# A hybrid decoder step on one core: sampling attention over the memory in one pass, the recurrent unit inside the input product, and dilated keys ahead of values

### What does this kernel compute?

```python
# even layer: retention || dilated attention;  odd layer: sparse attention || RG-LRU
# then in each layer, for every token, attention over a memory:
def mem_attend(xn, k, v, w_q, q_g, w_o):          # k, v: 256 rows, 4 heads of 128
    q = rmsnorm((xn @ w_q).reshape(n, t, H_MEM, HEAD_DIM), q_g) * HEAD_DIM ** -0.5
    s = jnp.einsum('nthd,nmhd->nhtm', q, k)
    o = jnp.einsum('nhtm,nmhd->nthd', jax.nn.softmax(s, axis=-1), v)
    return o.reshape(n, t, -1) @ w_o
# odd layer: cq, 12 key and value tiles, gates, lx, ly = split(xn @ w_in)
def rglru(xb, h0, ...):                            # xb = lx, 8 blocks of 128
    xc = conv_b + sum(xin[:, j:j + t] * conv_w[j] for j in range(4))
    r, i = sigmoid(xc_blocks @ w_a + b_a), sigmoid(xc_blocks @ w_i + b_i)
    a = exp(-8 * r * softplus(-lam))
    b = sqrt(1 - a * a) * (i * xc)                 # h_t = a_t h_(t-1) + b_t
# output of the odd mixer: concat(sparse attention, gelu(ly) * h) @ w_out
```

### What does the change do?

It does four things. (1) `mdec_*` handles all eight sequences in one pass: queries stand in 32 columns a head with zeros for the other sequences, so scores of all accumulate in one bank, a head in each strip of 32 partitions; the turned probabilities go back into zeroed columns (`m_pz`), and the outputs accumulate likewise. Four sequences' K and V go to the ring, four to SPARE. (2) The odd input product takes its tiles in a new order (gates, lx, ly, then queries, keys and values), and the recurrence, the gates and the preparation run between its tiles. (3) The dilated keys go through the ring alone, the values through SPARE. (4) POOL loads the recurrence's tables before the product's tiles, and sends the gates before lx.

```diff
+OD_ORDER = [GT] + list(range(LX, LX + 8)) + list(range(LY, LY + 8)) + list(range(LX))
-            s.dil_first = ring.segment(4)
-            s.dil_seg = ring.segment(8 * (NB - 1), (1,) * 8)
-            s.dil_last = ring.segment(4)
+            s.dil_seg = ring.segment(SLOTS * NB)
...
-            s.lru_seg = ring.segment(1)
-            s.mdec_seg = ring.segment(NB, (2,) * SLOTS)
+            s.mdec_seg = ring.segment(SLOTS, (2,) * SLOTS)
# dil_pe, outputs: V from SPARE
-                        pe.wait_ge(ring_full[seg.slot(j0 + m // 5)], seg.arrived(j0 + m // 5, r))
+                        pe.wait_ge(spare_full[m // 5], b * 16 + 16)
# memory
+        def mdec_pe(pe, layer):
+            pe.wait_ge(sem("mdec_q"), layer + 1)
+            for b in range(NB):
+                unit, full, arrived = mem_unit(layer, b)
+                pe.wait_ge(full, arrived)
+                for h in range(HM):
+                    at_ = b * HM * NS + h * NS
+                    mm = pe.matmul(PS[h * NS:(h + 1) * NS, 4, 0:NM], m_qb[:, at_:at_ + NS], unit[:, h * NM:(h + 1) * NM], start=(b == 0), stop=(b == NB - 1))
+            mm.then_inc(sem("mdec_sc"), 1)
+            pe.wait_ge(sem("mdec_exp"), layer + 1)
+            for i in range(2):
+                mm = pe.transpose(PS[:, 5, i * P:(i + 1) * P], m_p[:, i * P:(i + 1) * P], IDENT)
...
+            for b in range(NB):
...
+                for i in range(2):
+                    for h in range(HM):
+                        mm = pe.matmul(PS[h * NS:(h + 1) * NS, 6, 0:P], m_pz[:, at_:at_ + NS], V[:, i, h, :], ...)
+                if b < SLOTS:
+                    mm.then_inc(ring_used, 1)
...
+        def mdec_room(dve, chain):
+            dve.memset(m_qb, 0.0)
+            chain(dve.memset(m_pz, 0.0))
# odd product
+        QSLOT = list(range(24, 37)) + [36]
+        def odd_pe(pe, w, groups):
+            for u in range(w.n):
+                unit_pe(pe, w, u, 0, XH, XL, T, groups)
+                if u == 1:
...
+                    mm.then_inc(sem("gate_rows"), 1)
+                if u >= 3 and u % 2 == 1 and u < 3 + 2 * H:
+                    h = (u - 3) // 2
+                    pe.wait_ge(sem("lru_xc"), h + 1)
+                    if h:
+                        pe.wait_ge(sem("lru_sig"), h)
+                    pe.matmul(PS[:, 4, 0:LW], l_w[:, h * P:(h + 1) * P], l_xc, start=True, stop=True)
+                    pe.matmul(PS[:, 5, 0:LW], l_w[:, (H + h) * P:(H + h + 1) * P], l_xc, start=True, stop=True).then_inc(sem("lru_mm"), 1)
+                for p in range(14):
+                    if QSLOT[p] == u:
...
+                        if p > 1:
+                            pe.wait_ge(sem("mix_prep"), MIXED + p - 1)
+                        pe.wait_ge(sem("mix_sq"), MIXED + p + 1)
+                        pe.matmul(PS[:, 4 + p % 2, 0:T], q_rot[QRUN[p]], BIG[:, QTILES[p], :], start=True, stop=True).then_inc(sem("mix_rot"), 1)
+                        pe.matmul(PS[:, 6 + p % 2, 0:T], ONES, q_sq[p % 2], start=True, stop=True).then_inc(sem("mix_sum"), 1)
+        # odd_act: per tile the split of unit u + 2, then: u=1 Abs, Exp, gates' Exp; odd u 3..17 two sigmoids;
+        # u=18 Exp, 19 Tanh, 20 Ln, 21 Exp, 22 Gelu (all heads), 23 Sqrt; from 23 squares, Ln and Exp of the preparation
+        # odd_dve: per tile the copy out and the split of unit u + 2, then: u=1 log_rates; even u 2..16 convolved;
+        # odd u 3..17 gated; u=22 to 25 wide products and zeros; u=26, 27 half a scan each; 28, 29 outputs; from 24 prepared
# SP
+                    after_tiles(sp, s.w_in)
+                    def dil_values(b):
+                        for j in range(SLOTS):
+                            if not isinstance(b, int) or b:
+                                sp.wait_ge(spare_used, b * SLOTS + (j - SLOTS + 1))
+                            sp.dma_start(SPARE[:, j, 0:5 * 256], one(a["dil_v"], b * SLOTS + j)).then_inc(spare_full[j], 16)
+                    dil_keys(0)
+                    dil_values(0)
+                    dil_keys(1)
+                    with sp.Fori(0, NB - 2) as b:
+                        dil_keys(b + 2)
+                        dil_values(b + 1)
+                    dil_values(NB - 1)
...
+                for b in range(NB):
+                    unit, full, _ = mem_unit(layer, b)
+                    if b < SLOTS:
+                        sp.wait_ge(ring_used, s.mdec_seg.may_fill(b))
+                    if b == SLOTS:
+                        after_tiles(sp, s.w_q)
+                    sp.dma_start(unit[:, 0:1024], a["mem_k"][layer * NB + b]).then_inc(full, 16)
+                    sp.dma_start(unit[:, 1024:2048], a["mem_v"][layer * NB + b]).then_inc(full, 16)
# POOL
-            after_tiles(pool, od.w_in)
+            pool.wait_ge(x_lo, 25)
             pool.dma_start(l_par, a["lru_par"]).then_inc(tables_in, 16)
+            pool.dma_start(l_w, a["lru_w"]).then_inc(tables_in, 16)
             pool.wait_ge(sem("gates"), 1)
...
+            after_tiles(pool, od.w_in)
+            pool.dma_start(o["lx"], BIG[:, LX:LX + H, :]).then_inc(outs_out, 16)
+            pool.wait_ge(sem("lru_done"), 1)
+            pool.dma_start(o["lru_h"], l_r[:, :, :]).then_inc(outs_out, 16)
+            pool.wait_ge(outs_out, out_value["lru"])
+            pool.dma_start(ODT[:, 0:N_PWT], a["nsa_tab"]).then_inc(tables_in, 16)
+            pool.dma_start(ODT[:, N_PWT:N_END], a["pw"]).then_inc(tables_in, 16)
+            after_odd(pool)
```

More of the change, by code:

```diff
@@ L379, in build @@
         SPARE = at("spare", [P, SLOTS, SLOT], ZW)
+        spare_full, spare_used = [sem(f"spare_full{i}") for i in range(SLOTS)], sem("spare_used")
         MX = BIG[:, 16:16 + KT, 0:NM]
@@ new lines, in mem_unit, with mdec_act @@
+        def mem_unit(layer, b):
+            if b < SLOTS:
+                seg = layers[layer].mdec_seg
+                return slot(seg, b), ring_full[seg.slot(b)], seg.arrived(b)
+            taken = 16 * NB + 32 + (0 if layer == 0 else 32 + nsd_spare(b - SLOTS))
+            return SPARE[:, b - SLOTS, :], spare_full[b - SLOTS], taken
+        def mdec_act(act, layer):
+            act.wait_ge(sem("mdec_nm"), layer + 1)
+            act.activation(m_p, PS[:, 4, 0:NM], ACT.Exp, bias=u_nm, accum_out=u_l).then_inc(sem("mdec_exp"), 1)
@@ L1493, in lru_dve @@
+                chain(dve.tensor_copy(xs[:, :, 3:7], BIG[:, LX + h, TP:T].rearrange("p (b t) -> p b t", t=TS)))
+                cw = [l_par[:, L_CW + h * 4 + j:L_CW + h * 4 + j + 1] for j in range(4)]
+                chain(dve.tensor_scalar(l_xc, l_xin[:, 0:LW], cw[0], l_par[:, L_CB + h:L_CB + h + 1], ALU.mult, ALU.add))
                 for j in range(1, 4):
-                    ins = dve.scalar_tensor_tensor(out=l_xc, in0=l_xin[:, j:j + LW], scalar=row(l_par, h * 4 + (L_CW + j), 1), in1=l_xc,
-                                                   op0=ALU.mult, op1=ALU.add)
+                    ins = dve.scalar_tensor_tensor(out=l_xc, in0=l_xin[:, j:j + LW], scalar=cw[j], in1=l_xc, op0=ALU.mult, op1=ALU.add)
@@ new lines, in prepared @@
+            def prepared(p):
+                tile = BIG[:, QTILES[p], :]
+                dve.wait_ge(sem("mix_rot"), MIXED + p + 1)
+                dve.tensor_tensor(q_t2, PS[:, 4 + p % 2, 0:T], SIND[:, 0:T], ALU.mult)
+                chain(dve.scalar_tensor_tensor(out=q_t1, in0=tile, scalar=GAIN[:, QGAIN[p]:QGAIN[p] + 1], in1=COSD[:, 0:T], op0=ALU.mult, op1=ALU.mult))
+                chain(dve.tensor_tensor(tile, q_t1, q_t2, ALU.add))
+                dve.wait_ge(sem("mix_rstd"), MIXED + p + 1)
+                dve.tensor_tensor(tile, tile, q_rs[p % 2], ALU.mult).then_inc(sem("mix_prep"), 1)
@@ L2057, in _ @@
                 after_att(pe, s.matt)
-                mdec_pe(pe, s.mdec, s.mdec_seg)
-                pe.wait_ge(sem("mdec_done"), s.mdec.end)
+                mdec_pe(pe, layer)
+                pe.wait_ge(sem("mdec_done"), layer + 1)
                 lin_pe(pe, s.w_o, groups(1))
@@ L2109, in _ @@
                 after_att(act, s.matt)
-                mdec_act(act, s.mdec)
-                act.wait_ge(sem("mdec_done"), s.mdec.end)
+                mdec_act(act, layer)
+                act.wait_ge(sem("mdec_done"), layer + 1)
                 split_act(act, groups(1), T)
```

438 lines of the change are left out of this document (225 added, 213 removed).

### What did one profiled run look like?

How to read it: one execution, slowest core, us unless ns; L and a number is a source line. 1 busy time by engine, 2 the same in 40 slices (tenths; PEclk the granted TensorE clock), 3 DMA queues, 4 the chain that set the end, 5 groups by cost and what they waited for, 6 DMA issues and landing times.

```text
span 3670.3 us, 63061 instructions
## 1 busy us (share of the span) xinstructions
PE 3272.1 (89%) x23462; PEld 3054.3 (83%) x23462; DVE 1828.0 (50%) x2932; ACT 1365.5 (37%) x1923; POOL 55.5 (2%) x102
## 2 busy tenths in 40 slices
PE   8999986897899999999999825569878999999998
PEld 7999973796699999999999813349767999999998
DVE  4444642454465655565654345435445545454453
ACT  4344750344343333333343233224434333333332
POOL 0000000000000000000000001000000000000000
PEclk9999998997799999999999958869977999999999
DMA  5444439642355555464544302065324444444442
GB/s 208 149 139 146 143 124 331 240 150 82 120 178 186 180 175 192 165 206 165 185 157 161 134 18 99 26 205 182 126 82 149 161 160 160 162 160 166 161 163 106
DMA packets 100099, 568.99 MB, mean 155 GB/s; under 512 B 12098, under 2 KB 13250, under 8 KB 46002
## 3 DMA queue, kind: packets, MB, share of 16 engines
q1 hardware_dynamic: 87842, 521.07, 41.3%
q0 software_dynamic: 8720, 37.94, 3.1%
q10 hardware_dynamic: 3456, 8.91, 0.7%
HBM read 552.10 MB, written 15.76 MB: 155 GB/s over the span
## 4 chain that ended last, share of the span: by engine, by line
PE 85%; DVE 4%; ACT 4%; DMA 3%; issue 2%; SPq 1%; DVEq 0%; ACTq 0%; POOL 0%; POOLq 0%
PE ps L566 25%; PE ps L567 24%; PE ps L573 24%; DMA ring<-in_dil_v 1%; PE ps L1366 1%; PE ps L1379 1%; PE ps L767 1%; PE ps L489 1%; DMA ring<-in_dil_k 1%; PE ps L1138 1%; ACT arena L1601 0%; PE ps L1254 0%; PE ps L1237 0%; PE ps L1767 0%; PE ps L977 0%
## 5 line engine op out<-in xcount | busy, mean ns | idle before, releaser
L566 PE MATMUL ps<-x_hi,w_hi 128*128 128x288 f32 (+1 forms) x4560 | 1259.1, 301 | 32.0 <-DVE x_lo L528 20.3
L567 PE MATMUL ps<-x_lo,w_hi 128*128 128x288 f32 (+1 forms) x4560 | 1245.4, 299 | 0.0
L541 ACT ACTIVATE w_hi<-ring 128x1024 fp32r<-128x1024 f32 (+1 forms) x842 | 858.2, 1039 | 958.6 <-PE ps L573 949.0
L549 DVE TENSOR_TENSOR w_lo<-ring,w_hi 128x1024 fp32r<-128x1024 f32 (+1 forms) x842 | 975.3, 1199 | 49.4 <-ACT w_hi L541 49.4
L566 PEld LDWEIGHTS ps<-x_hi,w_hi 128*128 128x128 f32 x4560 | 873.5, 192 | 46.2 <-issue 24.7
L567 PEld LDWEIGHTS ps<-x_lo,w_hi 128*128 128x128 f32 x4560 | 876.9, 192 | 1.8
L573 PE MATMUL ps<-x_hi,w_lo 128*128 128x288 f32 (+1 forms) x4560 | 709.0, 298 | 0.0
L573 PEld LDWEIGHTS ps<-x_hi,w_lo 128*128 128x128 f32 x4560 | 649.4, 190 | 0.0
L566 PE MATMUL ps<-hid_hi,w_hi 128*128 128x288 f32 x2048 | 557.3, 297 | 16.0 <-DVE hid_lo L702 16.0
L567 PE MATMUL ps<-hid_lo,w_hi 128*128 128x288 f32 x2048 | 555.2, 297 | 0.0
L566 PEld LDWEIGHTS ps<-hid_hi,w_hi 128*128 128x128 f32 x2048 | 386.6, 189 | 17.8 <-issue 17.8
(11 more groups left out here) (371 smaller groups left out, 2259.2 us busy)
## 6 DMA issues: line engine op xcount, KB each, us to landing
ring<-in_mlp SPq DMA_DIRECT2D x256, 1024.0 KB, 4.8
ring<-in_ev_w_in SPq DMA_DIRECT2D x56, 1024.0 KB, 5.1
ring<-in_od_w_in SPq DMA_DIRECT2D x37, 1024.0 KB, 4.8
ring<-in_w_out SPq DMA_DIRECT2D x32, 1024.0 KB, 4.9
ring<-in_dil_k SPq DMA_DIRECT2D x32, 640.0 KB, 5.7
ring<-in_dil_v SPq DMA_DIRECT2D x32, 640.0 KB, 6.0
ring<-in_mem_w_kv SPq DMA_DIRECT2D x16, 1024.0 KB, 4.8
cmp_pages<-in_cmp POOLq DMA_DIRECT2D x64, 256.0 KB, 2.9
```

The lines of the kernel that those rows point to most:

```text
L541: act.activation(WH[:, (w.chunk + c) % CHUNKS, 0:cw], slot(w.seg, j)[:, half * CH:half * CH + cw], ACT.Copy).then_inc(w_hi, 1)
L549: dve.tensor_tensor(WL[:, (w.chunk + c) % CHUNKS, 0:cw], slot(w.seg, j)[:, half * CH:half * CH + cw], WH[:, (w.chunk + c) % CHUNKS, 0:cw]. ...
L566: pe.matmul(bank, h, hi[:, half * kc + k, 0:cols], start=(half == 0 and k == 0), stop=False)
L567: pe.matmul(bank, h, lo[:, half * kc + k, 0:cols], start=False, stop=False)
```

### What were the times without the change?

| what | value |
|---|---|
| median of 3 runs | 3670.06 us (3666.41 to 3671.2) |
| the profiled execution | 3671.91 us |
| its span in the trace | 3670.3 us |
| mean granted PE clock | 0.927 |
| HBM read, written | 552.10 MB, 15.76 MB |

### What was expected?

Product matmuls stay, so gains lie where PE does something else: recurrence and preparation 104.5, memory pass 89, dilated attention 18, together 211.5 us. 3671.9 - 211.5 = 3460.4, less 1.8 gives 3459 us, range 3432 to 3495.

### Faster or slower?

Faster: a run takes 5.9% less time than it did.

| | before | after |
|---|---|---|
| median, us | 3670.18 (4 runs) | 3453.17 (4 runs: 3445.18 to 3458.74) |
| profiled execution, us | 3671.9 | 3445.18 |
| its span, us | 3670.3 | 3443.6 |

The ratio is 0.9409 (95% interval 0.9386 to 0.9432): faster, with 217 us less. The forecast was 3459 us, range 3432 to 3495.

The account below looks back on a forecast made before the run.

Parts of the forecast that it names:

- fourteen of these are 13.7 us: Odd product: fourteen preparations moved between its tiles, each adding 0.98 us on PE, 13.7 us in all.
- DVE is late: Rival, odd product: PE waits for DVE at 8 heads and 14 preparations, +54 us, 3513; chance 0.06.
- covered by the two-tile lead: Odd product: new loads on POOL's queue and its 17 gate DMAs cost nothing; uncovered, 0 and some 8 x 1 us.
- the slower rival: Odd product: PE's new waits drop its clock to 1.2 GHz, doubling tiles and additions, 3720 us; chance 0.02.
- half the time may be at each clock: Memory pass: reason for taking 14 us, ends 12 and 20; scores 3.4 to 4.1 us at full clock, 6.8 at half.
- The rival without overlap: Memory pass: the heads' strips don't run beside each other, +20 us a layer, 3499; chance 0.03.
- SP's new wait ... costs nothing, as 40 us of attention lie behind it: Dilated attention: SP's wait for the product's end ahead of the first keys costs nothing.
- at 365 it takes 100.5: Dilated attention: 36.7 MB after 547.7 at 365 GB/s take 100.5 us, ending at 648.2 against 667.5.
- my first rival: Dilated transfers no faster with eight slots (8 us won), and recurrence tables 7 us later: 3476; chance 0.08.
- this sign of a wrong forecast: Whole kernel: forecast is wrong if the span before or after the changed stages moves by more than 5 us.
- Part 1's upper end of 114: Recurrence and preparation moved into the odd product: best-case gain 114 us, against 104.5 expected and 90 at worst.
- Part 3's 25: Dilated attention, keys first: best-case gain 25 us at 387 GB/s, against 18 expected and 8 at worst.

Follow-up runs that it names:

- the run with early outputs: Changed kernel with lx and lru_h written out as soon as their tiles are out, not after the whole product: median 3445.98 us.
- The longer convolution: Changed kernel with one DVE operation repeated four times more in each of the odd product's 8 convolutions: median 3462.38 us.
- the run with four open: Changed kernel with all eight slots, but at most four dilated-attention transfers open at once: 3453.72 us, stage 100.1 us.
- the four executions with four slots: Two executions each of the kernel before and of the changed kernel with the dilated loads back in four ring slots: stage 124.9, 120.9, 120.3 and 115.8 us.
- the first experiment: Changed kernel run again without edit: median 3455.79 us. Its reading (a): the runs differ in the even layer's input product alone.

### Why was the prediction right?

**The product** was to grow by 24.0 and grew by 21.2. The price of a preparation, 7.41 - 6.43 = 0.98, is what the new tiles show (7.41 apart), and a pair with a head's two gate products stands 7.49 + 6.42 = 13.91 apart, 1.05 over two plain ones (1.06 said). The step that was off is "fourteen of these are 13.7 us": two of the fourteen lie behind the last tile, where I had priced them a second time in the tail. Twelve are 11.8, and 11.8 + 8.5 + 0.5 = 20.8. The 1.3 for stalls was 0.4.

**The tail** was to be 28.5 and was 28.7. The tables land 23.1 us after the last tile (23 said), the last preparation ends 8.8 us after it (8), and 5.7 us follow the tables (5.5). Within the 23.1 us two errors cancel, and that is luck: both outputs took 12.6 us (15 said), the tables 8.3 after a gap of 0.8 (7 said). The path was right: it was a chain of transfers, as the forecast had it, and the run with early outputs shows that it was the bound.

**DVE's margin.** The rival "DVE is late" did not occur. But the reason for costing it at nothing was half wrong: "covered by the two-tile lead". The longer convolution shows that the lead covers nothing of that; what held was the margin alone, which came out at 1.1 us where I had worked out 0.3. A tile's copy, split and convolution took 5.3 us of the 6.4, not 6.1, as the convolution is 2.7 us inside the product (1810.93 to 1813.60) and was 3.2 outside it.

**The clock** stayed at 0.99 in the product, and the slower rival fell with that. The Trainium skill, "TensorE: Matmul & The Clock Gate", section "HAM oscillation — how this bites in real kernels", makes it depend on gaps between bursts of matmuls; PE was busy 259.00 of 259.00 us, so there were none to try the rule on.

**The memory pass** was to take 14 us and took 11.0 and 12.7. The price of the matmuls held: scores 3.7 us (3.4 to 4.1 said), outputs 3.7 (3.4 said), at full clock. Two terms were too large. One is "half the time may be at each clock": layer 0 ran at the full clock throughout, and in layer 1 only the outputs were longer (3.17 and 2.44 us for the two bursts at clock 0.69, not 1.95 and 1.93 at 1.00). The other is the short steps in series, said to be some 5 us and 3.6 in either layer. With that layer 0 lies outside its own bounds of 12 to 20 us, which the forecast had named as a sign that it is wrong. The rival without overlap said +20 a layer; taking the overlap away cost 18.6 and 15.3.

**Keys first** was to give 18 and gave 20.7 in the two traces, but two errors cancel in that. One is in "SP's new wait ... costs nothing, as 40 us of attention lie behind it". The wait is harmless; what I left out is that the keys and values, moved ahead, share the DMA engines with POOL's table for the prompt's attention, which ends the wait of that attention: 4.42 us became 8.25, +3.8 (3.6 to 3.8 in front of the stage). The other is the rate, "at 365 it takes 100.5": it was 388 GB/s over the stretch 548.70 to 644.50 and 411 in its middle, so my first rival, transfers no faster, was wrong, too. The Trainium skill, "DMA: Bandwidth & Descriptors", section "Where 436 GB/s comes from", puts the limit from HBM at about 358 GB/s a core; the trace disagrees, with 411 GB/s of loads over 75.6 us, and I should have trusted the row with 387. The forecast had the higher rate from filling the idle share (328 at 0.91 makes 360 at 1.0). The share did fill, but that is a part of the gain only, as worked out at the run with four open. Against the mean of the four executions with four slots the part is worth 120.5 - 100.5 - 3.8 = 16 us.

**The sum** for the profiled execution was 3460.4 and came out at 3445.2: 10 of the 15.2 from the parts above (221.5 against 211.5), 5.2 from stretches whose code is the same. Of these 5.2, 2.8 lie in the even product, whose last exponential began at 496.4 and not 499.2 us, a difference between executions (see the clock below). So this sign of a wrong forecast, more than 5 us outside the stages, was met too, just. The median, 3453.17, missed the forecast by 6 only because it lies 8 us above the profiled execution, where I had taken 1.8 off; that the miss is so small is luck.

**The bounds.** Part 1's upper end of 114 doesn't follow from its terms: 157.0 - 22.7 - 22 is 112.3. Part 3's 25 leaves out the 1.3 for the first gap, which the 18 takes off. The inner range of 3438 to 3482 takes the distance of the worse ends in both directions; the better ends (9.5, 5 and 7 us, summed as squares) give 3446 for its lower bound. None of this moves the forecast itself.

### What carries over to other kernels?

Cost a step that is moved into another by what its engine adds there in series, and check which of its instances really go in, so that none is priced twice. When loads are moved earlier, list every small transfer that starts in the same few us and whose landing something waits for: here the table took 8.3 us instead of 4.4, and letting it land first gave back 1.9 to 3.9 us. Where a stage is bound by transfers, count how often a slot is free when a transfer could start, and not only how many may be open (four did as well as eight here); and after a long chain is folded into a product, look at what the outputs and tables behind it still wait for.

### What did the runs show of the hardware?

- **Transfers of 640 KB from HBM, by the number open**: 6.1 us each with four, 9.3 with six and 11.4 with up to eight, while the rate stayed at 407 to 411 GB/s. In a ring of four slots that are refilled when they come free, 5.7 to 6.1 us each at 337 to 366 GB/s.
- **The granted clock differs between executions of the same code.** From 100 to 180 us, deep in the even product, its mean was 0.96 or 1.00. The changed kernel's stretch there:

```profile
100.00:180.00 80.00, 80.00 (x551) 73.64 (x550) 39.10 (x63) 31.88 (x47) 0.00 (x0) 1.00 0.43 152
```

The kernel before:

```profile
100.00:180.00 80.00, 80.00 (x534) 74.28 (x533) 36.29 (x58) 30.45 (x44) 0.00 (x0) 0.96 0.44 148
```

The 0.96 of the kernel before comes from two places, one from 117 and one from 155 us: there the clock is at 0.50 (1.2 GHz), 7 us in all, and at 1.00 (2.4 GHz) everywhere else, while PE is busy 80.00 of 80.00 us. Three of 14 traces had a mean of 1.00, and the last head's exponential of that product began at 494.2 to 496.4 us; at 0.96 it began between 496.9 and 500.3. The kernel before had 0.96 in both of its traces. What makes the clock fall there stays open.
- **The sparse attention** (first to last of its scores, code unchanged by any edit) took 76.9 to 77.3 us at clock 0.89 (three traces), 78.0 and 78.1 at 0.84 (four), and 81.1 to 82.8 at 0.73 to 0.76 (seven). The early outputs' trace is one of the last kind (81.1), so 3 of its 10 us don't show in its span. The swings of the even product (6 us) and of this stage (6 us), and one of 5 us in what follows the second memory pass (884.1 to 889.3 us), are together about as large as the 14 us between the changed kernel's runs. So reading (a) of the first experiment, the even product alone, is not the whole; which of the swings a given execution had is seen only in those with a trace.
